# Reordering the retention and S5 stage, and starting its output product from the S5 half

## The diff under test

The four pairs are interleaved with the S5 products in a new order, with two local and two scanned S5 products first. Copies of the retention output go from VectorE to ScalarE, the variance is scaled and rooted in one ScalarE operation with epsilon as its bias, and the decayed query goes to GpSimd. The S5 tiles are split before the last pairs are normalised, the gate product runs tile by tile, its barrier becomes a note, and the output product takes its inputs in the order 4 to 7, 0 to 3. The weights are loaded in that order.

```diff
     for c in range(2):
-        plan_x(l_out, 8, c * 512, 512)
+        plan_x(l_out, 8, c * 512, 512, 4)
...
         pair_scores_pe(p, 0)
-        local_pe(p, 0)
-        for pr in range(4):
+        for j in range(2):
+            local_pe(p, j)
+            scanned_pe(p, j)
+        for pr in range(2):
             pair_out_pe(p, pr)
-            if pr < 3:
-                pair_scores_pe(p, pr + 1)
-            if pr:
-                norm_var_pe(p, pr - 1)
-            if pr < 3:
-                scanned_pe(p, pr)
+            pair_scores_pe(p, pr + 1)
+            local_pe(p, pr + 2)
             norm_mean_pe(p, pr)
-            if pr != 2:
-                local_pe(p, min(pr + 1, 3))
-        norm_var_pe(p, 3)
-        scanned_pe(p, 3)
+            scanned_pe(p, pr + 2)
+            norm_var_pe(p, pr)
+        pair_out_pe(p, 2)
+        pair_scores_pe(p, 3)
+        norm_mean_pe(p, 2)
+        pair_out_pe(p, 3)
+        norm_var_pe(p, 2)
+        norm_mean_pe(p, 3)
...
     def heads_act(q):
...
+        for j in range(2):
+            s5_out_act(q, j)
+        for pr in range(2):
+            ret_copy_act(q, pr)
+            if pr == 0:
+                s5_out_act(q, 2)
+            norm_square_act(q, pr)
+            norm_root_act(q, pr)
         q.wait_ge(*pe("y5", 3))
         for j in range(4):
             q.act(SS3[:, j, :], SS3[:, j, :] if j < 3 else bank_of(("y5", j))[:, :], ACT.Gelu_apprx_tanh, ("ss", j))
         q.free(("y5", 3))
...
+        ret_copy_act(q, 2)
+        split_act(q, "ss", sp, lambda k: SS3[:, k, :], range(4))
+        norm_square_act(q, 2)
+        norm_root_act(q, 2)
+        ret_copy_act(q, 3)
+        norm_square_act(q, 3)
...
     def heads_dve(v):
...
-        decayed_dve(v)
...
         pair_masks_dve(v, 0)
...
+        for pr in range(2):
+            pair_masks_dve(v, pr + 1)
+            norm_centre_dve(v, pr)
+            norm_out_dve(v, pr)
+        pair_masks_dve(v, 3)
+        norm_centre_dve(v, 2)
+        split_dve(v, "ss", sp, lambda k: SS3[:, k, :], range(4))
+        norm_centre_dve(v, 3)
+        norm_out_dve(v, 2)
...
     def glu_act(q):
-        split_act(q, "ss", sp, lambda k: SS3[:, k, :], range(4))
-        dense(q, conv_hi, X, [512], 4, leave_as(q, "glu", lambda c, m: a(2048 + m * 512, 512), ACT.Sigmoid))
+        q.wait_ge(*pe("rsc", 3, 1))
+        q.wait_ge(*pool("qd"))
+        high_mixed(q, 0)
+        high_mixed(q, 1)
+        for m in range(4):
+            q.wait_ge(*pe("glu", 0, m))
+            q.act(GLU[:, m, :], bank_of(("glu", 0, m))[:, :], ACT.Sigmoid, ("glu", m))
+            q.free(("glu", 0, m))
+            if m:
+                high_mixed(q, 3 + m)
+        q.note(("all", "glu done"))
+        conv_hi(q, X, q.u + NUNIT)
+        high_mixed(q, 7)
+        conv_hi(q, X, q.u + NUNIT + 1)
+        norm_root_act(q, 3)
+        high_mixed(q, 2)
+        high_mixed(q, 3)
+        q.u += 2
...
-        dense_pe(p, X, "glu", [512], of_parts("ss", sp), 4)
-        all_wait(p, "glu done")
-        dense_pe(p, X, "out2", [512, 512], of_parts("mix2", mxp), 8)
+        by_tiles_pe(p, X, "glu", 0, of_parts("ss", sp), 4, after_glu_tile_pe(p))
+        p.note(("all", "glu done"))
+        dense_pe(p, X, "out2", [512, 512], mixed_parts, 8)
```

More of the change, by code:

```diff
@@ L593, in build, with plan_x @@
     HCH = [512, 512, 256, 128]
-    def plan_x(w, kt, lo, n):
+    def plan_x(w, kt, lo, n, first=0):
         kp = SLOT // n
-        for k in range(0, kt, kp):
+        for k in list(range(first, kt, kp)) + list(range(0, first, kp)):
             if len(X.pieces) == 30:
@@ L1187, in build @@
     R8 = SM[:, 160:192]
+    epsc = SM[:, 240:241]
     C1 = float(np.float32(6.28125))
@@ L3023, in first_dve @@
     def first_dve(v):
+        v.fill(epsc, EPS)
         for k in range(8):
@@ L3401, in pair_out_pe @@
         p.wait_ge(*dve("states"))
-        p.wait_ge(*dve("qd"))
+        p.wait_ge(*pool("qd"))
         for ch in range(1, 4):
@@ L3411, in norm_mean_pe @@
         p.wait_ge(*loaded("t_b64"))
-        p.wait_ge(*dve("gn in", pr))
+        p.wait_ge(*act("gn in", pr))
         p.claim(("gn mean", pr))
@@ L3431, in heads_pe, with after_glu_tile_pe, f, ret_copy_act @@
         pair_scores_pe(p, 0)
-        local_pe(p, 0)
-        for pr in range(4):
+        for j in range(2):
+            local_pe(p, j)
+            scanned_pe(p, j)
+        for pr in range(2):
             pair_out_pe(p, pr)
-            if pr < 3:
-                pair_scores_pe(p, pr + 1)
-            if pr:
-                norm_var_pe(p, pr - 1)
-            if pr < 3:
-                scanned_pe(p, pr)
-            norm_mean_pe(p, pr)
-            if pr != 2:
-                local_pe(p, min(pr + 1, 3))
-        norm_var_pe(p, 3)
-        scanned_pe(p, 3)
-    def heads_act(q):
[L3448 to L3457, removed]
+            pair_scores_pe(p, pr + 1)
+            local_pe(p, pr + 2)
+            norm_mean_pe(p, pr)
+            scanned_pe(p, pr + 2)
[6 more added lines that the diff above has]
+        norm_mean_pe(p, 3)
+    def after_glu_tile_pe(p):
+        def f(c, m):
+            if m == 0:
+                norm_var_pe(p, 3)
+        return f
+    def ret_copy_act(q, pr):
+        q.wait_ge(*pe("ret", pr, 1))
+        if pr >= 2:
+            q.wait_ge(*dve("normed", pr - 2))
+        q.copy(OTs[pr % 2], bank_of(("ret", pr))[:, :], ("gn in", pr))
+        q.free(("ret", pr))
+    def norm_square_act(q, pr):
+        q.wait_ge(*dve("gn centred", pr))
+        q.act(SQ_, XCs[pr % 2], ACT.Square, ("gn square", pr))
+    def norm_root_act(q, pr):
+        q.wait_ge(*pe("gn var", pr))
+        q.act(OTs[pr % 2], bank_of(("gn var", pr))[:, :], ACT.Sqrt, ("gn root", pr), scale=1.0 / 64, bias=epsc)
+        q.free(("gn var", pr))
+    def heads_act(q):
+        for j in range(2):
[6 more added lines that the diff above has]
+            norm_root_act(q, pr)
         q.wait_ge(*pe("y5", 3))
@@ L3461, in heads_act, with s5_out_act, decayed_pool @@
         q.free(("y5", 3))
[L3463 to L3469, removed]
+        ret_copy_act(q, 2)
[4 more added lines that the diff above has]
+        norm_square_act(q, 3)
+    def s5_out_act(q, j):
+        q.wait_ge(*pe("y5", j))
+        q.copy(SS3[:, j, :], bank_of(("y5", j))[:, :])
+        q.free(("y5", j))
+    def decayed_pool(g):
+        g.wait_ge(*loaded("t_qdec"))
+        g.tt(QD.rearrange("p a (c t) -> p a c t", t=128), Q3.rearrange("p a (c t) -> p a c t", t=128),
              QD_.rearrange("p (a t) -> p a t", t=128).unsqueeze(2).to_broadcast([128, 4, 4, 128]), ALU.mult, "qd")
@@ L3517, in pair_masks_dve, with norm_centre_dve @@
             v.free(("rsc", pr, hl))
[L3519 to L3522, removed]
+    def norm_centre_dve(v, pr):
+        v.wait_ge(*pe("gn mean", pr))
+        v.stt(XCs[pr % 2], bank_of(("gn mean", pr))[:, :], -1.0 / 64, OTs[pr % 2], ALU.mult, ALU.add,
+              ("gn centred", pr))
+        v.free(("gn mean", pr))
     def norm_out_dve(v, pr):
@@ L3527, in norm_out_dve @@
         v.tt(XCs[pr % 2], XCs[pr % 2], OTs[pr % 2], ALU.mult)
-        v.tt(G3[:, pr, :], XCs[pr % 2], G3[:, pr, :], ALU.mult)
+        v.tt(G3[:, pr, :], XCs[pr % 2], G3[:, pr, :], ALU.mult, ("normed", pr))
     def xr(lo, n, split=False):
@@ L3586, in s5_chain_pe @@
             p.mm(PB[b][:, :], jmT, VV[:, g0 * 64:(g0 + 8) * 64], True, True, name)
-        for _ in range(4):
+        for _ in range(5):
             yield
@@ L3593, in s5_chain_pe @@
             p.mm(PB[b][:, :], jmT, ZZ[:, g0 * 512:(g0 + 1) * 512], True, True, ("zi", g0))
-        for _ in range(3):
+        for _ in range(2):
             yield
@@ L3709, in scanned_pe, with high_mixed, low_mixed, mixed_parts @@
         p.inuse.remove(b)
+    GLU = a(18432, 2048, 512)
     def glu_act(q):
-        split_act(q, "ss", sp, lambda k: SS3[:, k, :], range(4))
-        dense(q, conv_hi, X, [512], 4, leave_as(q, "glu", lambda c, m: a(2048 + m * 512, 512), ACT.Sigmoid))
-    def glu_dve(v):
[L3716 to L3722, removed]
+        q.wait_ge(*pe("rsc", 3, 1))
[16 more added lines that the diff above has]
+        q.u += 2
+    def glu_dve(v):
+        low_mixed(v, 0)
+        low_mixed(v, 1)
+        for m in range(4):
+            v.wait_ge(*act("glu", m))
+            v.tt(MX2[:, 4 + m, :], SS3[:, m, :], GLU[:, m, :], ALU.mult, ("normed", 4 + m))
+            if m:
+                low_mixed(v, 3 + m)
+        v.note(("all", "glu done"))
+        low_mixed(v, 7)
+        conv_lo(v, X, v.u + NUNIT)
+        conv_lo(v, X, v.u + NUNIT + 1)
+        norm_out_dve(v, 3)
+        low_mixed(v, 2)
+        low_mixed(v, 3)
+        v.u += 2
+    def high_mixed(q, k):
+        q.wait_ge(*dve("normed", k))
+        split_act(q, "mix2", mxp, lambda k: MX2[:, k, :], [k])
+    def low_mixed(v, k):
+        split_dve(v, "mix2", mxp, lambda k: MX2[:, k, :], [k])
+    def mixed_parts(k):
+        return of_parts("mix2", mxp)((k + 4) % 8)
     def mixed_act(q):
```

(6 more changed lines are left out.)

## What the kernel has to compute

```python
ret = retention(rotary(heads(q), pos), rotary(heads(k), pos), heads(v))
ret = head_layer_norm(ret).transpose(0, 2, 1, 3).reshape(bsz, s_len, RET_WIDTH)
ret = (jax.nn.silu(g.astype(jnp.float32)) * ret).astype(h.dtype)
ssm = s5_mixer(u, ...)
return jnp.concatenate([ret, ssm], axis=-1) @ w_out
...
def head_layer_norm(x):
    mu = jnp.mean(x, axis=-1, keepdims=True)
    xc = x - mu
    return xc * lax.rsqrt(jnp.mean(xc * xc, axis=-1, keepdims=True) + NORM_EPS)
...
# the end of s5_mixer
    y = jax.nn.gelu(y.reshape(bsz, s_len, S5_WIDTH))
    y = y * jax.nn.sigmoid(y @ w_glu.astype(f32))
```

## Baseline

| quantity | value |
|---|---|
| median of 3 runs | 2923.93 us (2920.68 to 2927.28) |
| the profiled execution's own time | 2925.58 us |
| its span | 2923.8 us |
| PE busy | 2769.2 us (95%) |
| DVE busy | 1581.8 us (54%) |
| ACT busy | 1141.1 us (39%) |
| POOL busy | 248.9 us (9%) |
| mean granted TensorE clock | 0.972 |

### One profiled run, no edit

How to read it: one execution, slowest core, us unless ns; L and a number is a source line. 1 busy time by engine, 2 the same in 40 slices (tenths; PEclk the granted TensorE clock), 3 DMA queues, 4 the chain that set the end, 5 groups by cost and what they waited for, 6 DMA issues and landing times.

```text
span 2923.8 us, 33774 instructions
## 1 busy us (share of the span) xinstructions
PE 2769.2 (95%) x13072; PEld 1993.4 (68%) x13072; DVE 1581.8 (54%) x1981; ACT 1141.1 (39%) x1442; POOL 248.9 (9%) x241
## 2 busy tenths in 40 slices
PE   7987899999999999999989989999999999999998
PEld 4855575556655555556577758888887767888887
DVE  6557653556655545556453665443466566434446
ACT  4242313445554444445423234323344265322324
POOL 1064730000100000000000000000000000000000
PEclk9998989999999999999989989999999999999999
DMA  7244839999999999999863215332322211333210
GB/s 246 71 140 137 286 118 394 407 411 415 415 416 416 415 370 357 414 416 419 349 229 99 80 34 175 88 107 91 104 87 90 83 30 47 93 91 104 91 58 29
DMA packets 163226, 615.96 MB, mean 211 GB/s; under 512 B 15349, under 2 KB 33667, under 8 KB 112532
## 3 DMA queue, kind: packets, MB, share of 16 engines
q1 hardware_dynamic: 149232, 571.39, 52.0%
q0 software_dynamic: 9872, 30.84, 3.1%
q10 hardware_dynamic: 3956, 11.52, 1.1%
HBM read 596.88 MB, written 25.43 MB: 213 GB/s over the span
## 4 chain that ended last, share of the span: by engine, by line
PE 43%; DVE 4%; ACT 1%; DMA 1%; issue 1%; DVEq 0%; SPq 0%; ACTq 0%
PE ps L274 42%; DVE arena L194 1%; DMA arena<-row_scratch 1%; DVE arena L217 1%; PE ps L292 1%; DVE arena_r L205 0%; DVE arena L205 0%; DVE ring_r L480 0%; ACT arena L239 0%; DVE arena L213 0%; ACT wunits L470 0%; PE ps L286 0%; DVE arena L199 0%; DVE H L194 0%; DVE arena L201 0%
## 5 line engine op out<-in xcount | busy, mean ns | idle before, releaser
L274 PE MATMUL ps<-arena_r,wunits 128*128 128x512 f32 (+1 forms) x3520 | 1097.5, 393 | 10.9 <-DVE arena_r L194 5.7
L480 DVE TENSOR_TENSOR ring_r<-ring,wunits 128x1024 fp32r<-128x1024 f32 (+1 forms) x513 | 614.4, 1219 | 631.7 <-ACT wunits L470 619.7
L470 ACT ACTIVATE wunits<-ring 128x1024 fp32r<-128x1024 f32 (+1 forms) x513 | 529.6, 1049 | 716.5 <-PE ps L274 684.8
L274 PEld LDWEIGHTS ps<-arena_r,wunits 128*128 128x128 f32 x3520 | 661.7, 190 | 157.3 <-issue 12.0
L274 PE MATMUL ps<-arena_r,ring_r 128*128 128x512 f32 (+1 forms) x1760 | 687.2, 390 | 0.0
L274 PE MATMUL ps<-wunits,arena_r 128*128 128x512 f32 x1792 | 511.4, 398 | 3.7 <-ACT wunits L470 3.7
L274 PEld LDWEIGHTS ps<-wunits,arena_r 128*128 128x128 f32 x1792 | 333.7, 188 | 89.6 <-ACT wunits L470 11.1
L274 PEld LDWEIGHTS ps<-arena_r,ring_r 128*128 128x128 f32 x1760 | 333.2, 189 | 69.5
L274 PE MATMUL ps<-ring,arena 128*64 128x512 f32 (+2 forms) x1408 | 352.7, 587 | 14.5 <-issue 5.7
L274 PE MATMUL ps<-arena 128*64 128x512 f32 (+10 forms) x1436 | 250.5, 423 | 30.0 <-ACT arena L239 8.4
L274 PEld LDWEIGHTS ps<-ring,arena 128*64 128x64 f32 (+1 forms) x1408 | 118.5, 144 | 201.9 <-issue 180.6
(11 more groups left out here) (191 smaller groups left out, 1895.4 us busy)
## 6 DMA issues: line engine op xcount, KB each, us to landing
ring<-in_w_gu SPq DMA_DIRECT2D x163, 1024.0 KB, 16.8
ring<-in_w_down SPq DMA_DIRECT2D x125, 1024.0 KB, 16.4
arena<-in_w_gu SPq DMA_DIRECT2D x93, 1024.0 KB, 16.2
ring<-in_w_ada SPq DMA_DIRECT2D x48, 512.0 KB, 5.5
ring<-in_ffn_w_gate SPq DMA_DIRECT2D x44, 512.0 KB, 3.7
ring<-in_ffn_w_up SPq DMA_DIRECT2D x44, 512.0 KB, 3.7
ring<-in_ffn_w_down SPq DMA_DIRECT2D x40, 512.0 KB, 3.6
ring<-in_diff_w_qkv SPq DMA_DIRECT2D x24, 512.0 KB, 3.7
```

The source lines that it names most:

```text
L274: ins = self.e.matmul(o, l_, r_, start=start, stop=stop, skip_group_check=True)
L470: q.inc(q.e.activation(h, raw, ACT.Copy), (st.tag, "hi", i))
L480: q.inc(q.e.tensor_tensor(lo, raw, h.bitcast(F32), ALU.subtract), (st.tag, "lo", i))
```

## Measured

New time over old: 0.995, so faster.

The kernel after takes 2912.76 us (median of 12 runs, 2902.15 to 2919.78) against 2924.14 us (median of 12 runs of before beside them): 11.4 us less, a ratio of 0.995 with a 95% interval of 0.9939 to 0.9961. Its profiled execution has a span of 2912.2 us against 2923.8 us, 11.6 us less, at the same mean granted clock, 0.972.

A forecast was written before the change was run, and what follows sets the result against it. TensorE was taken to bound this stretch. Saved: 13 us of waits, 2 us of clock, 3 us of clock around the last S5 products, 2 us at the stage's start; given back: 6 us. Net 14 us: 2910 us (2903 to 2920).

The forecast's parts named there:

- the low clock: TensorE's slow matmuls after stops: 3 us saved around the last S5 products, 2 us at the output product's start.
- the three waits of 3.6, 5.2 and 4.5 us: TensorE's stops for VectorE's copy, S5 split and mixed-tile split around the gate product: 13.3 us in all, 13 us counted saved.
- Two short waits for masks: At the start of the stage: the sum counted 2 us saved there.
- the 4.5 us fall nearly whole: Before the output product: the mixed-tile split wait goes, with 2 us of clock behind it, by beginning with the S5 half.
- about 6 us of standing: Between the last S5 product and the gate product: TensorE waits for ScalarE's copies of pairs 2 and 3, 6 us given back.
- it might end slower: ScalarE holds TensorE after every pair: four stops of 5 us, low clock throughout, 2935 us; chance of slower 0.06.

## Review

### Why the prediction was right, and where a term was off

The forecast was 2910 us (2903 to 2920 us), 14 us less than before; the kernel after took 2912.76 us, 11.4 us less. The direction and the main mechanism were right, and one term of the sum, the low clock, was mis-sized.

The main cause of the gain is the hand-over from the gate product to the output product. Before, the engines met at a barrier, split eight tiles, and TensorE stood for 4.5 us; the next 5 us ran at a granted clock of 0.54. After, the S5 half of the output product follows the gate product with no stop and at a clock of 1.00. From the end of the gate product to the row sums behind the output product it is 54.40 us instead of 61.20 us, 6.80 us less. The whole stage, from the state products of the retention to those row sums, became 10.75 us shorter (134.25 to 123.50 us). With the new hand-over alone, on the old order ahead of it, the traces show the same stage 7.4 us shorter, and with the new order ahead alone 3.5 us (there the old hand-over became 2.4 us longer). The times of those two kernels, 2919.81 and 2920.36 us against 2925.14 us, do not divide the gain: their ratios to before are 0.9988 (0.9973 to 1.0003) and 0.9977 (0.9961 to 0.9993). The division rests on one profile of each.

- That the three waits of 3.6, 5.2 and 4.5 us ahead of and behind the gate product would go: right. None is left. (The first was for the copy of the last pair, pair 3, not of the third.) Two short waits for masks at the start of the stage, 1.1 and 0.4 us, went too, where 2 us were counted. By an estimate the new order would have done there by itself: VectorE had the masks of pair 0 ready 8.5 us before TensorE wanted them, and the decayed query that it gave away had taken it 2.3 us.
- That the 4.5 us fall nearly whole, with 2 us of clock behind them: right, 6.80 us. The last pair's low part came 12.7 us into the output product, and its unit was due about 16 us in. Beginning with the S5 half is what hides that normalisation: with the retention half first the output product stood for 6.3 us and took 8.0 to 9.2 us longer.
- That about 6 us of standing would be given back between the last S5 product and the gate product, behind ScalarE: too high for that place, and near in size only by luck. Two stops lie there, 3.85 us in all: 2.44 us behind a table load and the Gelus, as forecast, and 1.41 us behind the root of pair 2, which stands ahead of the copy of pair 3; the table load counted for that root ran ahead of its data and cost nothing. A third stop, 1.41 us, was overlooked and makes it 5.3 us. It lies 19 us earlier: ScalarE had the square of pair 0 behind the copy of the third S5 tile, and that copy waited for a product that TensorE had just been given.
- The term that was mis-sized is the low clock. The sum counted 2 us saved at the start of the output product and 3 us around the last S5 products (for which no row was read), 5 us, and left the 3 us on the gate product where they were. Measured by granted clock times length, the output product's 2.3 us went, the last S5 products had 1.7 us to give and not 3, and the gate product's 3.0 us went as well: it ran at full clock. But two stretches of 7.0 us among the retention products, behind the first two stops, now ran at 0.56 and 0.55. In all the low clock cost 7.0 us before and 6.2 us after: 0.8 us saved where 5 us were counted.

So 13.3 us of long waits and 1.5 us of short ones went, 5.3 us of new ones came, and 0.8 us of clock were saved: 10.3 us, against the 10.75 us measured in the stage. The waits came out 0.5 us better than the sum had them (9.5 us against 13 + 2 - 6 = 9 us) and the clock some 4 us worse. With the square of pair 0 put ahead of the S5 copy, an exchange of two operations, the stage took 5.6 us less than in the kernel after: 1.4 us are the stop, 2.9 us the clock of the 46 matmuls behind it (4.04 us instead of 6.92 us), and 1.2 us that of the 32 matmuls behind the next stop (5.74 us instead of 6.97 us). The last of these is not shown to come from the exchange, as those 32 matmuls had clocks of 0.72 and 1.00 in two other kernels that kept the stop. That kernel took 2906.6 us, 0.994 of before; the kernel after had 0.995, and 0.9936 in five further runs, so the times alone do not show this gain.

That it might end slower, with a stop behind ScalarE after every pair and a low clock throughout, did not come: there were three stops, none over 2.44 us.

### What to carry to other kernels

Where a barrier stands between two products, look for a half of the second one's inputs that is ready early, and begin with it: here this took away both the stop and the low clock behind it. An engine that runs in order must not have an operation that TensorE waits for behind one that itself waits for TensorE's latest product; follow each new order engine by engine with that question. And a short stop is to be priced with the clock behind it: where the stop of 1.4 us was taken out, the 46 matmuls behind it became 2.9 us shorter as well.

### What the runs showed of the hardware that was not expected

A stop of 1.41 us ahead of the variance of pair 0 was followed by a granted clock of 0.56 to 0.71 over the next 5.7 to 7 us in all four profiles that had it; a stop of the same length ahead of the mean of pair 3 was followed by a full clock in all of them. What TensorE did ahead of it was different (whether that is the reason was not tested): scanned products of 64x64 at full clock before the first, retention products at 0.55 to 1.00 before the other.

In kernels with the same instructions up to that point, the clock behind the first two stops was 0.56 and 0.55, 0.71 and 0.72, or 0.70 and 1.00, a difference of up to 3.5 us up to the mean of pair 3; in two profiles of one kernel it was the same. The kernel with 0.56 and 0.55 had its weights loaded in the new order, the other two kernels in the old one. The Trainium skill, page "TensorE: Matmul & The Clock Gate", Part 1, says that the same kernel shows different numbers of slow matmuls at its start from run to run. In the middle of a kernel the two profiles of one kernel here don't show that (6.92 and 6.88 us for the same 46 matmuls); only profiles of different kernels differ.
